# Column order of the 512-column matmuls in a two-block transformer kernel: two tokens of the high part, then two of the low part

## The edit

The moving operand of the 512-column matmul (`pair`, 2 parts x 256 tokens, 4 bytes each) is read as tokens 0 and 1 of the high part, tokens 0 and 1 of the low part, tokens 2 and 3 of the high part, and so on. The output's pattern is permuted in the same way, so each column lands at the PSUM address that it had before. The 256-column matmul behind it, the weights, the waits and all other engines' instructions stay.

```diff
@@ def joined(o, s, k, nb, pair, first, last):
                 wh, wl = lin(s, w_hi), lin(s, w_lo)
                 m = slice(nb * P, (nb + 1) * P)
-                pe.matmul(o, wh[:, k, m], pair, start=first, stop=False, skip_group_check=True)
+                pe.matmul(o.rearrange("p (h t e) -> p t h e", h=2, e=2), wh[:, k, m],
+                          pair.rearrange("p h (t e) -> p t h e", e=2), start=first, stop=False, skip_group_check=True)
                 return pe.matmul(o[:, 0:T], wl[:, k, m], pair[:, 0, :], start=False, stop=last, skip_group_check=True)
```

## What the kernel has to compute

```python
def _swiglu(x, w_in, w_out):
    gate, up = jnp.split(x @ w_in, 2, axis=-1)
    return (jax.nn.silu(gate) * up) @ w_out

def swiglu(h, wg, wu, wd):
    return (jax.nn.silu(h @ wg) * (h @ wu)) @ wd

def first_block(x, ...):
    ...
        h = h + 0.5 * _swiglu(_rmsnorm(h, ffn1_norm[i]), ffn1_w_in[i], ffn1_w_out[i])
    ...

def second_block(x, c, ...):
    ...
        x = x + 0.5 * g1[:, None, :] * swiglu(h, ffn1_wg[i], ffn1_wu[i], ffn1_wd[i])
    ...
```

## Baseline

| what | before |
|---|---|
| median of 2 runs | 1516.89 us (1515.89 to 1517.89) |
| profiled execution, first to last instruction | 1515.1 us |
| TensorE matmul busy | 1482.7 us, 98% |
| VectorE busy | 1177.7 us, 78% |
| ScalarE busy | 819.8 us, 54% |
| mean granted TensorE clock | 0.998 of full speed |
| HBM read | 339.18 MB, mean of all traffic 226 GB/s |

### Profiler output for the unedited kernel

How to read it: one execution, slowest core, us unless ns; L and a number is a source line. 1 busy time by engine, 2 the same in 40 slices (tenths; PEclk the granted TensorE clock), 3 DMA queues, 4 the chain that set the end, 5 groups by cost and what they waited for, 6 DMA issues and landing times.

```text
span 1515.1 us, 22326 instructions
## 1 busy us (share of the span) xinstructions
PE 1482.7 (98%) x9258; PEld 1317.9 (87%) x9258; DVE 1177.7 (78%) x1394; ACT 819.8 (54%) x998; POOL 49.6 (3%) x40
## 2 busy tenths in 40 slices
PE   8999999899999999999999899999999999999998
PEld 6888889898888988888888888889888889988886
DVE  6988989689889778889667798888866566786654
ACT  6645354575553575444577665455645445565442
POOL 1000015200000000000000000000000000000000
PEclk9999999999999999999999999999999999999999
DMA  8988955279889559889534398897555555465551
GB/s 286 310 290 285 340 190 167 84 253 309 297 281 324 178 192 305 291 284 310 163 112 142 131 302 291 284 327 247 189 187 181 182 166 168 141 220 179 185 183 66
DMA packets 275972, 341.69 MB, mean 226 GB/s; under 512 B 6931, under 2 KB 256939, under 8 KB 275872
## 3 DMA queue, kind: packets, MB, share of 16 engines
q1 hardware_dynamic: 273904, 334.74, 66.8%
q0 software_dynamic: 1968, 5.54, 1.1%
HBM read 339.18 MB, written 2.63 MB: 226 GB/s over the span
## 4 chain that ended last, share of the span: by engine, by line
PE 87%; DVE 7%; ACT 4%; issue 1%; DMA 1%; DVEq 0%; SPq 0%; ACTq 0%
PE banks L1688 43%; PE banks L1689 22%; PE banks L1620 5%; PE banks L1622 5%; PE banks L1621 5%; DVE w_lo L990 1%; ACT w_hi L533 1%; DVE xn L1061 1%; DVE ada_acc L1108 1%; ACT xs L563 1%; DVE x_res L1134 1%; PE banks L1760 1%; ACT xn L552 1%; DVE xs L1009 1%; DMA ada<-in_ada_w 1%
## 5 line engine op out<-in xcount | busy, mean ns | idle before, releaser
L1688 PE MATMUL banks<-xs,w_hi 128*128 128x512 f32 x1952 | 687.4, 396 | 3.6 <-DVE w_lo L990 3.6
L990 DVE TENSOR_TENSOR w_lo<-raw,w_hi 128x2048 fp32r<-128x2048 f32 (+1 forms) x241 | 538.1, 2237 | 169.3 <-ACT w_hi L533 169.0
L533 ACT ACTIVATE w_hi<-raw 128x2048 fp32r<-128x2048 f32 (+1 forms) x249 | 464.3, 1868 | 217.7 <-PE banks L1689 182.8
L1689 PE MATMUL banks<-xs,w_lo 128*128 128x256 f32 x1952 | 547.9, 281 | 0.0
L1688 PEld LDWEIGHTS banks<-xs,w_hi 128*128 128x128 f32 x1952 | 368.4, 189 | 92.1 <-DVE w_lo L990 4.8
L1688 PE MATMUL banks<-g_pair,w_hi 128*128 128x512 f32 x1056 | 370.4, 393 | 0.0
L1689 PEld LDWEIGHTS banks<-xs,w_lo 128*128 128x128 f32 x1952 | 368.8, 189 | 0.0
L1689 PE MATMUL banks<-g_pair,w_lo 128*128 128x256 f32 x1056 | 294.7, 279 | 0.0
L1688 PEld LDWEIGHTS banks<-g_pair,w_hi 128*128 128x128 f32 x1056 | 197.9, 187 | 47.1
L1689 PEld LDWEIGHTS banks<-g_pair,w_lo 128*128 128x128 f32 x1056 | 197.9, 187 | 0.0
L1108 DVE SCALAR_TENSOR_TENSOR ada_acc<-ada,c_act,ada_acc 128x1152 f32<-128x1152 f32 x124 | 175.3, 1414 | 9.3 <-DMA ada<-in_ada_w 6.5
(11 more groups left out here) (302 smaller groups left out, 1696.0 us busy)
## 6 DMA issues: line engine op xcount, KB each, us to landing
ada<-in_ada_w SPq DMA_DIRECT2D x128, 576.0 KB, 6.5
raw<-in_ffn_wg SPq DMA_DIRECT2D x44, 1024.0 KB, 5.4
raw<-in_ffn_wu SPq DMA_DIRECT2D x44, 1024.0 KB, 5.4
raw<-in_ffn_w_in SPq DMA_DIRECT2D x43, 1024.0 KB, 6.3
raw<-in_ffn_wd SPq DMA_DIRECT2D x32, 1024.0 KB, 5.2
raw<-in_ffn_w_out SPq DMA_DIRECT2D x16, 1024.0 KB, 5.2
raw<-in_ffn_wd SPq DMA_DIRECT2D x16, 768.0 KB, 4.6
raw<-in_attn_w_qkv SPq DMA_DIRECT2D x12, 1024.0 KB, 5.3
```

Of the source, the lines that this page charges most:

```text
L533: act.activation(w_hi[:, s, 0:width(c)], raw[:, s, 0:width(c)], ACT.Copy).then_inc(hi_ready, 1)
L990: dve.tensor_tensor(w_lo[:, s, 0:width(c)], raw[:, s, 0:width(c)], w_hi[:, s, 0:width(c)].bitcast(F32), ALU.subtract).then_inc(lo_ready, 1)
L1688: pe.matmul(o, wh[:, k, m], pair, start=first, stop=False, skip_group_check=True)
L1689: return pe.matmul(o[:, 0:T], wl[:, k, m], pair[:, 0, :], start=False, stop=last, skip_group_check=True)
```

## Expected

It took TensorE, 98% busy, to bound the kernel, with 3008 x 0.235 = 707 us in the 512-column matmuls. With no column, matmul, weight load or wait removed, the sum was 1517 + 0 = 1517 us, 8 times in 10 between 1495 and 1590.

## Timing with the edit

The edit cost 19.8% of the run time.

| what | before | after |
|---|---|---|
| median | 1516.89 us (2 runs) | 1817.99 us (2 runs, 1817.28 to 1818.71) |
| ratio, 95% interval | 1 | 1.1985 (1.1964 to 1.2006) |
| profiled execution | span 1515.1 us | 1818.71 us, span 1816.9 us |
| mean granted TensorE clock | 0.998 | 0.996 |

The account below looks back on a forecast made before the run.

Parts of the forecast that it names:

- TensorE's column rate alone sets the end: Whole kernel: TensorE is 98% busy, and only the rate at which it streams columns counts; a pair takes about 0.352 us.
- the waits for other engines do not count: 512-column matmul of `joined`: its waits on other engines sum to 3.6 us, all on VectorE's low parts of the weights.
- if a run of two is still fetched and accumulated as fast as a long run: 512-column matmul's read and write: runs of two cost nothing extra, sum 1517 + 0; likeliest case, within 2% given 0.58.
- a price per jump between the halves: 512-column matmul: each jump costs a beat, 707 us double, end near 2224 us; slower by over 2% given 0.32.
- 512 columns at one per beat of the 2.4 GHz level would take 0.213 us: 512-column matmul: a better order could return at most 3008 x 0.022 = 66 us; faster by over 2% given 0.10.
- nothing in the rows says that the loss comes from the order: 512-column matmul: the profile gave no sign that column order causes the loss, worth at most 66 us.
- the rule for PSUM: 512-column matmul's output: PSUM lines hold two fp32 values, so by the skill's rule runs of two are enough there.

## Afterwards

### Why the prediction was wrong

It said 1517 us, no change; the time was 1818 us (ratio 1.1985, 1.1964 to 1.2006).

- That TensorE's column rate alone sets the end, and that the waits for other engines do not count, was right. One 512-column matmul and the 256-column one behind it went from 0.352 to 0.453 us together, and 3008 such pairs make 304 us, against the 301 us measured.
- The step that failed is "if a run of two is still fetched and accumulated as fast as a long run", on which the forecast of no change rested. It holds for the accumulating and not for the fetching. With only the output's pattern in runs of two the kernel took 1517.34 us (ratio 0.9998); with only the moving operand read so it took 1818.12 us (ratio 1.1983). **The main cause is the read order of the moving operand in SBUF: read in runs of two tokens, in turn from the high and the low part, 512 columns take 0.33 us in place of 0.235.**
- That the boundaries at multiples of 16 bytes (lines, below) count in a read is shown by runs of four tokens, 16 bytes each. In rows that start 8 bytes off a multiple of 16 they were as slow as runs of two, in the other rows they took 0.24 to 0.25 us; padding the rows from 258 to 260 elements brought the kernel from 1647.78 to 1557.36 us.
- The prediction named the rival, a price per jump between the halves, with the sentence that a jump costs a beat and a run of two then takes twice its time. The sum does not follow from it: two columns and one beat more are three beats in place of two. At 2.4 GHz, 256 jumps of a beat add 0.107 us, and the kernel would end near 1838 us, not 2224. That is close to the 1818 us measured (0.39 ns per jump), but the form of the rival is wrong all the same. With 511 jumps, single tokens in turn from the high and the low part, the kernel took 1476.62 us, less than the kernel before with its single jump; and the padding of the rows saved 90 us without taking a jump away.
- The prediction saw that 512 columns at one per beat of the 2.4 GHz level would take 0.213 us and not 0.235, and said that "nothing in the rows says that the loss comes from the order". Most of that loss does come from the order: with single tokens in turn from two sources 512 columns took 0.217 us. A plain row is not the fastest read, so a new order can move the time either way. The forecast did not miss by this gain; it missed by the same belief, that the rate does not depend on the order.
- The prediction looked at the rule for PSUM alone, and the cost was on the SBUF side. The Trainium skill, "SBUF — State Buffer", section "Specifications (TRN2)", gives SBUF lines of 16 bytes, of which at least two hits are needed for full bandwidth. The line size agrees with the runs of four and their padding. The rule of two hits does not agree if consecutive columns are counted: runs of two hit each line twice in a row and took 1.39 times as long (0.327 against 0.235 us), and single tokens in turn, which leave the line at every column, were the quickest. For PSUM, the Trainium skill, "Advanced Engine Details and Errata", section "Memory Cachelines", says that any non-contiguous pattern significantly slows matmuls, and also that every two consecutive elements should be contiguous. The write in runs of two (ratio 0.9998) agrees with the second and not with the first.

What stays open is the mechanism behind the line. One reading was made up after six of the nine variants had run: two neighbouring columns are taken in one step, and what counts is whether the even and the odd columns each stay on a line for one, two or four steps in a row. It puts the orders with four (0.217 us) and with two (0.235 to 0.25) ahead of all those with one, and it foretold the 1475.89 us of single tokens in turn from two places 512 bytes apart in the same half. It missed with single tokens in turn from four places 256 bytes apart: it gave 1818 to 2204 us, and 1653.33 was measured. The orders with one step on a line differ widely: 0.275 us with those four places, 0.33 with runs of two from two sources, 0.43 to 0.44 with runs of two that lie 16 bytes apart and come back to a line 64 runs later. Nor does it tell plain rows (1517 us) from aligned runs of four (1557 us). So it is not enough. Whether both columns of a step lie on the same line, how soon a line is read again, and how near the lines lie may count too; none of these was tried apart.

### What to carry to other kernels

Where a stream of matmuls sets the time, compare the time from start to next start with the columns over the clock (512 columns: 0.213 us at 2.4 GHz). Here most of a gap of 10% in fp32r matmuls was the read order of the moving operand; the granted clock was 0.995 to 0.998. Read and write patterns of a matmul are to be judged apart: for 4-byte data, runs of two in the read made the 512 columns take 39% longer, and in the write cost nothing. Runs of four cost the kernel 130 us while every second row of one tile started 8 bytes off a multiple of 16, and 40 us once all rows started on one. An order that takes single tokens in turn from two places saved 41 to 42 us here in the read, but with the output written in order, so that the numbers computed are others. The output pattern that puts them right, single elements apart in PSUM, was not run, and what it costs is not known.

### What the runs showed of the hardware

- A plain read of fp32r rows is not TensorE's best: 512 columns took 0.235 us in plain order and 0.217 us with single tokens in turn from two rows or two halves of a row (1476.62 us, one run, against 1517.72, seven runs; 1475.89 against 1518.32 us, one run each), at granted clocks of 0.995 to 0.998.
- PSUM takes 512 columns in runs of two that jump between the halves of a bank at the rate of a plain write (1517.34 us, ratio 0.9998).
- Runs of two at a step of 16 bytes, 64 lines read four times over, are the slowest order tried: 0.43 to 0.44 us for 512 columns, 2203.53 us.
